# A streaming encoder layer on eight cores: last pool rows by a token-major product, later fourth rows, an earlier forget block and a new opening order

## The chip, the cores and the metric

The program runs on 8 cores of one Trainium2 chip (two dies of four cores). Each core does the same work on its own data, and no core waits for another. The metric is the device time of the slowest core, in microseconds (us); smaller is better. All rows of the profile below are of the slowest core of one profiled execution.

## The reference

One layer, for a long stream (8192 frames of 1024 channels per core) and for two short ones (2 x 32 frames per core, with a history):

```python
h = rmsnorm(x, g_pre_mix)
z = h @ w_in
u, zq, zf, zi, zg = jnp.split(z, [512, 1024, 1536, 2048], axis=-1)
u_ext = jnp.concatenate([pool_hist, u], axis=1)
y_pool = pool_mix(u_ext, n_valid, w_pool, pool_scale)   # window means over 2/4/8/16 frames minus the frame
new_pool = u_ext[:, -15:]                               # the last 15 rows of u: an output
q = silu(zq); fgate = lb + (1 - lb) * sigmoid(zf); kin = (1 - lb) * sigmoid(-zf)
S1, o = hgrn_run(S0, q, kin, zi, log(fgate))            # per head a 128x128 state, chunk by chunk
y_hg = rmsnorm(o, g_hg_norm) * silu(zg)
x = x + rmsnorm(concatenate([y_pool, y_hg]) @ w_out, g_post_mix)
h2 = rmsnorm(x, g_pre_ffn)
x = x + rmsnorm((silu(h2 @ w_gate) * (h2 @ w_up)) @ w_down, g_post_ffn)
return x, new_pool, S1
```

## The kernel before

**Tiles.** The stream is cut into 16 tiles of 512 frames, numbered 1 to 16; tile 0 is the pair of short streams (64 frames, "the sample"). The work is a list of small items, written as tuples, and every engine runs the same list from the front and does its share of each item. The place of an item in the list therefore sets the order on each engine, while the engines meet only at semaphores. No engine reorders anything: an instruction that waits holds all that stand behind it on its engine.

**Items.** N1S, N1R, N1C and N1T are the first norm of 128 rows (square sum on ScalarE, root on GpSimd, scaling on ScalarE, transpose on TensorE with the copy back on VectorE). W is one product with a block of `w_in`: eight matmuls of 512 columns; its kinds are u (pool input), q, f (forget gate), v, g (output gate). GA and GB make the decay of a head out of f (VectorE, with a product by q on GpSimd). NK, A, P, S, O, Q, OS, OY and TL are the chunk work of 128 frames, here called a quarter: A the masked scores, P the state updates of two chunks of 32 frames, S the state steps on VectorE with a cast on ScalarE, O and Q the outputs, OS and OY the head norm, TL the transpose. E is the pool's window mean: on GpSimd for tile 1, on VectorE afterwards. F is the product with `w_out`, FQ and FR its norm and the addition, N2S to N2T the second norm. G and U are the gate and up products, 22 pairs a tile, D the down products with DQ and DX. UH moves 16 columns of u to the front of their buffer.

**Order of the whole.** `plan_start` lists everything up to the first gate product: tiles 0 and 1 up to their second norm, and most of the W units of tile 2. Then for each tile p, `plan_a(p)` lists the G and U of tile p with the chunk work of tile p+1 and the first norm of tile p+2 put between them, and `plan_b(p)` the F of tile p+1 and the D of tile p with the W of tile p+2 between them.

**Weights.** Weights arrive in blocks of 1 MB in homes (four ring buffers, two halves of a row buffer, a part of the hidden buffer). `place_blocks` puts an LD or LR item where the home's last occupant was used for the last time. LD is a cast from float32 by GpSimd's DMA queue; it waits until the block that it replaces has been stored (ST). ST and LR are the store and the reload of the bf16 copy, both by SP's queue. LD, ST and LR thus stand in line with all else that GpSimd and SP do.

**Rows.** XL loads the four row groups of a tile by SP's queue. From tile 4 on they take the place of tile t-3, so SP waits there until those rows of y have been stored, which GpSimd's queue does in DX. UO stores the last pool rows: of tile 16 it takes them from the channel-major u (128 partitions by 15 columns), one DMA for each 128 channels, so each element is written by itself:

```python
if t == NT:
    h.activation(ufpT[:, i, :], bank(it)[:, 497:512], AF.Copy)
...
for g in range(4):
    h.dma_start(out=npp_d[:, g * 128:(g + 1) * 128].rearrange("r p -> p r"), in_=ufpT[:, g, :],
                allow_slow_non_contiguous=True).then_inc(S["st_misc"], 16)
```

The functions that the diff touches, with the line numbers of the profile:

## Time and profile before

| what | us |
|---|---|
| three timed runs | 2983.23, 3016.14, 3520.9 |
| the profiled execution | 2972.35 |
| its span on the slowest core, first to last instruction | 2970.6 |
| spans of the eight cores | 2950.6 to 2970.6 |

The profiled execution is 1.75 us longer than its span. The granted clock of TensorE, as a mean over the span, was 0.977 to 0.981 of full speed on all cores. In the rows, "issue" is time in which an engine waited for nothing that the profile shows, and a bracket names what ended the idle time before an instruction.

### The profile page before, as it was taken

How to read it: one execution, taken by the hardware profiler on the slowest of the kernel's cores; microseconds unless marked ns; L12 is line 12 of the kernel's file. 1: busy time of each engine (PE TensorE's matmuls, PEld its weight loads, DVE VectorE, ACT ScalarE, POOL GpSimd, SP SyncE). 2: the span in 40 equal slices, each digit the busy share in tenths (PEclk: the TensorE clock that was granted, in tenths of full speed). 3: DMA queues.
4: the chain of work that ended last, by engine and by line, in shares of the span. 5: the costliest groups of instructions: out<-in, count | busy, mean ns of one | idle time of the engine just before them, and what ended most of it. 6: DMA issues, size and time to landing. Idle time of an engine off the chain costs nothing.

```text
span 2970.6 us, 46630 instructions; the slowest of 8 cores (2950.6 to 2970.6 us)
## 1 busy us (share of the span) xinstructions
PE 2801.1 (94%) x15380; PEld 1286.3 (43%) x15380; DVE 1651.5 (56%) x2261; ACT 1015.2 (34%) x2276; POOL 508.9 (17%) x860
## 2 busy tenths in 40 slices
PE   5688997999999999999999999999999999995998
PEld 2334443444444444444444444444444444442443
DVE  4546456555665656566565755566575556653522
ACT  3543333333342333323333433333333333431311
POOL 2421111212121121112112121211212121210100
PEclk9799998999999999999999999999999999997999
DMA  9265589776656756566665756665675656669543
GB/s 200 93 116 126 139 210 231 196 234 175 219 151 187 205 165 221 155 229 162 201 188 165 216 166 216 158 226 151 186 217 168 212 165 218 160 186 90 166 171 110
DMA packets 263430, 531.20 MB, mean 179 GB/s; under 512 B 191648, under 2 KB 194558, under 8 KB 215964
## 3 DMA queue, kind: packets, MB, share of 16 engines
q1 hardware_dynamic: 249004, 462.16, 54.6%
q0 software_dynamic: 14192, 66.06, 9.3%
q8 instruction: 129, 2.11, 0.3%
q14 instruction: 105, 0.86, 0.1%
HBM read 458.07 MB, written 59.34 MB: 174 GB/s over the span
## 4 chain that ended last, share of the span: by engine, by line
PE 84%; DVE 5%; issue 3%; DMA 3%; ACT 2%; SPq 2%; POOL 1%; DVEq 0%; ACTq 0%; POOLq 0%
PE psum L934 35%; PE psum L948 20%; PE psum L809 11%; PE psum L919 8%; PE psum L815 7%; SPq L1509 1%; DVE S L1233 1%; PE psum L865 1%; DVE S L1236 1%; DMA ring<-wgu_s 1%; DVE hT L1290 1%; DMA y<-xb 1%; PE psum L890 1%; DVE yhg L1252 1%; DMA xb<-x 1%
## 5 line engine op out<-in xcount | busy, mean ns | idle before, releaser
L934 PE MATMUL psum<-actF,ring 128*128 128x512 bf16 x5568 | 1253.5, 381 | 44.5 <-DMA ring<-wgu_s 35.2
L934 PEld LDWEIGHTS psum<-actF,ring 128*128 128x128 bf16 x5568 | 528.3, 98 | 668.2 <-issue 56.4
L948 PE MATMUL psum<-ring,hT 128*128 128x512 bf16 x2816 | 654.3, 379 | 1.0 <-DVE hT L1290 1.0
L1290 DVE TENSOR_TENSOR hT<-sgate,psum 128x512 bf16<-128x512 bf16 x352 | 241.3, 686 | 466.4 <-PE psum L934 408.4
L948 PEld LDWEIGHTS psum<-ring,hT 128*128 128x128 bf16 x2816 | 274.9, 98 | 333.4 <-issue 4.1
L1097 ACT ACTIVATE sgate<-psum 128x512 bf16<-128x512 f32 (+1 forms) x374 | 212.6, 569 | 499.5 <-PE psum L934 490.5
L809 PE MATMUL psum<-actT,ring 128*128 128x512 bf16 x1472 | 350.3, 383 | 1.5 <-DVE actT L1155 1.5
L1048 ACT ACTIVATE Sbf<-S 128x512 bf16<-128x512 f32 x256 | 161.1, 629 | 435.4 <-DVE S L1236 435.1
L1339 POOL TENSOR_SCALAR stat<-stat 128x1 f32<-128x1 f32 (+1 forms) x260 | 83.2, 320 | 1272.7 <-ACT junk L1056 716.0
L815 PE MATMUL psum<-ring,actT 128*128 128x512 bf16 x1024 | 247.5, 387 | 3.8 <-DVE fb L1271 2.8
L1341 POOL TENSOR_TENSOR stat<-stat,cst 128x1 f32<-128x1 f32 (+1 forms) x260 | 220.6, 849 | 38.9 <-POOL stat L1339 0.6
L809 PEld LDWEIGHTS psum<-actT,ring 128*128 128x128 bf16 x1472 | 144.9, 99 | 178.1 <-issue 7.5
L1209 DVE RECIPROCAL fb<-tE 128x512 f32<-128x512 f32 (+1 forms) x68 | 216.5, 3184 | 8.0 <-DVE tE L1194 7.8
L919 PE MATMUL psum<-ring,yT 128*128 128x512 bf16 x960 | 209.6, 379 | 5.4 <-DVE hT L1290 5.4
L1236 DVE TENSOR_TENSOR S<-S,dec 128x512 f32<-128x512 f32 x256 | 178.8, 698 | 27.1 <-DVE S L1233 0.5
L1233 DVE TENSOR_TENSOR S<-S,psum 128x512 f32<-128x512 f32 x256 | 174.1, 680 | 8.9 <-PE psum L865 7.6
L1411 POOL TENSOR_TENSOR qf<-qf,tE 128x512 bf16<-128x512 bf16 x64 | 74.5, 1163 | 518.5 <-DVE tE L1194 494.9
L815 PEld LDWEIGHTS psum<-ring,actT 128*128 128x128 bf16 x1024 | 101.1, 99 | 128.7 <-issue 13.0
L919 PEld LDWEIGHTS psum<-ring,yT 128*128 128x128 bf16 x960 | 93.5, 98 | 119.9 <-issue 7.7
L1271 DVE TENSOR_TENSOR fb<-psum,gpm_bc 128x1024 f32<-128x1024 f32 (+1 forms) x65 | 79.5, 1223 | 105.8 <-ACT junk L1072 105.8
L1146 DVE SCALAR_TENSOR_TENSOR xn<-xb,stat,early 128x1024 bf16<-128x1024 f32 x56 | 71.7, 1280 | 113.6 <-DMA actF<-xn 113.6
L1309 DVE TENSOR_SCALAR stat<-stat 128x1 f32<-128x1 f32 (+1 forms) x65 | 13.8, 212 | 214.0 <-ACT junk L1105 213.0
(175 smaller groups left out, 2050.0 us busy)
## 6 DMA issues: line engine op xcount, KB each, us to landing
ring<-wgu_s SPq DMA_DIRECT2D x160, 1024.0 KB, 6.4
ring<-win_s SPq DMA_DIRECT2D x70, 1024.0 KB, 6.3
ring<-wdn_s SPq DMA_DIRECT2D x58, 1024.0 KB, 5.1
xb<-x SPq DMA_DIRECT2D x64, 512.0 KB, 10.3
y<-xb POOLq DMA_DIRECT2D x64, 512.0 KB, 4.5
ring<-wout_s SPq DMA_DIRECT2D x30, 1024.0 KB, 4.8
ring<-wdn_s SPq DMA_DIRECT2D x30, 768.0 KB, 6.0
ring<-w_gu POOLq DMA_DIRECT2D x14, 1024.0 KB, 11.0
```

Source lines behind the costliest of these rows:

```text
L809: ins = h.matmul(bank(it)[:, 0:T], sv[:, kc, i * 128:(i + 1) * 128], aT[:, kc, 0:T], start=(kc == 0), stop=(kc == 7))
L815: ins = h.matmul(bank(it)[0:P, :], aT[:, kc, i * 128:i * 128 + P], sv[:, kc, :], start=(kc == 0), stop=(kc == 7))
L919: ins = h.matmul(bank(it)[0:P, :], yT_of(t)[:, kc, j * 128:j * 128 + P], sv[:, kc, :], start=(kc == 0), stop=(kc == 7))
L934: ins = h.matmul(bank(it)[:, 0:T], sv[:, 0 if k == "G" else 1, kc, lo:lo + 128], actF_of(t)[:, kc, 0:T], start=(kc == 0), stop=(kc == 7))
L948: ins = h.matmul(bank(key)[0:P, :], hT_of(t)[:, fc, j * 128:j * 128 + P], sv[:, f, :], start=(fc == 0), stop=(fc == NFC - 1))
L1048: h.activation(Sbf[g % 4][:, :, :], S_out(t, j, c), AF.Copy).then_inc(S["s_bf"], 1)
L1097: h.activation(sgate[g % 2][:, 0:T], bank(it)[:, 0:T], AF.Silu).then_inc(S["g_evac"], 1)
L1209: h.reciprocal(tE2[:, 0:T], tE1[:, 0:T]).then_inc(S["gb_rec"], 1)
L1233: h.tensor_tensor(Sx, Sa, bank(("P", t, j, c)).rearrange("p (h v) -> p h v", h=4), ALU.subtract).then_inc(S["s_sub"], 1)
L1236: h.tensor_tensor(Sx, Sx, dec_of(t)[:, :, cg:cg + 1].to_broadcast([128, 4, 128]), ALU.mult).then_inc(S["s_mul"], 1)
L1290: h.tensor_tensor(hT_of(t)[:, fc, 0:T], sgate[g % 2][:, 0:T], bank(it)[:, 0:T], ALU.mult).then_inc(S["u_hm"], 1)
L1341: h.tensor_tensor(stat_of(t)[0:P, out:out + n], stat_of(t)[0:P, e:e + n], mhalf[0:P, 0:n], ALU.pow).then_inc(osem, 1)
```

## The change

Five things are edited.

1. The last 15 pool rows are computed a second time, token-major. A new item WT multiplies columns 497 to 511 of the normed rows of tile 16 with the whole u block (eight matmuls, 15 x 512 out), ScalarE copies the result to a buffer, and UO stores it with one DMA of 15 rows of 2 KB. The four small copies on ScalarE and the four element-wise DMAs go. WT and UO stand behind the last u unit; before, UO stood at the end of that stage. UO now waits for that copy.
2. XL of tile 4 moves from place 2 of `plan_a(2)` to place 12.
3. GpSimd issues the cast of the forget block first, then the identity, then the cast of the q block, and only then its memsets.
4. SP waits for the second cast before it loads the sample's rows, for the fourth before the sample's states, and for the fifth before the rows of tile 2. The fourth block is now u and the fifth g, as they are first used in that order.
5. `plan_start` is one written-out list. It has the same items; their order on every engine is new.

```diff
 def plan_start():
-    out = flat(norm1(1))
-    out += [f1[0], ("GA", 1, 0), f1[1], ("GB", 1, 0), f1[2], ("GA", 1, 1), ("N1S", 0, 0), ("N1R", 0, 0)]
...
+    return [
+        ("N1R", 1, 0), ("N1R", 1, 1), ("N1S", 1, 0), ("N1T", 1, 0), ("N1T", 1, 1), ("N1S", 1, 1), ("N1C", 1, 0),
...
+        ("W", 0, "u", 0), ("NK", 1, 0), ("S", 1, 0, 0), ("W", 0, "q", 1), ("A", 1, 0), ("P", 1, 0, 0), ("N1S", 2, 0),
+        ("W", 1, "v", 3), ("S", 1, 0, 1), ("P", 1, 0, 1), ("W", 0, "q", 2), ("O", 1, 0), ("W", 1, "g", 0),
...
+    ]
 def plan_a(p, NT):
-        side.setdefault(28 if p == 1 else 2, []).append(("XL", t2))
+        side.setdefault(28 if p == 1 else 12 if p == 2 else 2, []).append(("XL", t2))
 def plan_b(p, NT):
+            if wb == "u" and j == 3 and t2 == NT:
+                main += [("WT", t2), ("UO", t2)]
...
-    if withw and t2 == NT:
-        side.setdefault(len(main), []).append(("UO", t2))
 tensor_program:
+            elif k == "WT":
+                sv = weights(it).rearrange("p (k n) -> p k n", k=8)
+                rows_ready(q, it[1], 3)
+                take(it)
+                for kc in range(8):
+                    ins = h.matmul(bank(it)[0:15, :], actT_p[:, kc, 497:512], sv[:, kc, :], start=(kc == 0), stop=(kc == 7))
+                ins.then_inc(S["wt_full"], 1)
 scalar_program:
-                    if t == NT:
-                        h.activation(ufpT[:, i, :], bank(it)[:, 497:512], AF.Copy)
+            elif k == "WT":
+                q.wait_ge(S["wt_full"], 1)
+                q.wait_ge(S["n1_xd"], no("N1C", NT, 3) - n1c_pe)
+                h.activation(ufl, bank(it)[0:15, :], AF.Copy).then_inc(S["wt_evac"], 1)
 gpsimd_program:
+        load_cast(0)
         h.dma_start(out=ident[:, :], in_=cid_d).then_inc(S["ld_id"], 16)
+        load_cast(1)
         h.memset(hist, 0.0).then_inc(S["hist_zero"], 1)
 sync_program:
+        q.wait_ge(*landed(1))
         h.dma_start(out=xs_sb, in_=xs_d).then_inc(S["ld_xs"], 16)
+        q.wait_ge(*landed(3))
         for c in range(2):
             h.dma_start(out=S_s[c], in_=sh_d[c].rearrange("h k v -> k h v")).then_inc(S["ld_sh"], 16)
...
-                    if t > 3:
+                    if t == 2:
+                        q.wait_ge(*landed(4))
+                    elif t > 3:
...
-                    for g in range(4):
-                        h.dma_start(out=npp_d[:, g * 128:(g + 1) * 128].rearrange("r p -> p r"), in_=ufpT[:, g, :],
-                                    allow_slow_non_contiguous=True).then_inc(S["st_misc"], 16)
+                    q.wait_ge(S["wt_evac"], 1)
+                    h.dma_start(out=npp_d, in_=ufl).then_inc(S["st_misc"], 16)
```

TensorE in the first quarter of tile 1's chunk work, before: A and the first P (`psum<-qf,nkT`, `psum<-v_bf,nk`), then the four g units and a u unit, and only then the second P.

```order
L848 MATMUL psum<-qf,nkT 128x128 x4
L865 MATMUL psum<-v_bf,nk 128x128 x8
L815 MATMUL psum<-ring,actT 128x512 x32
L809 MATMUL psum<-actT,xb 128x512 x8
L865 MATMUL psum<-v_bf,nk 128x128 x8
L809 MATMUL psum<-hT,ring 128x64 x16
L876 MATMUL psum<-v_bf,attm 128x128 x4
L809 MATMUL psum<-actT,xb 128x512 x8
L837 MATMUL psum<-ident,nkT 128x128 x4
L890 MATMUL psum<-Sbf,qf 32x128 x12
```

The same place on TensorE now, where the xb halves hold the g block:

```order
L862 MATMUL psum<-qf,nkT 128x128 x4
L879 MATMUL psum<-v_bf,nk 128x128 x8
L822 MATMUL psum<-ring,actT 128x512 x8
L879 MATMUL psum<-v_bf,nk 128x128 x8
L816 MATMUL psum<-hT,ring 128x64 x8
L890 MATMUL psum<-v_bf,attm 128x128 x4
L822 MATMUL psum<-xb,actT 128x512 x8
L851 MATMUL psum<-ident,nkT 128x128 x4
L816 MATMUL psum<-hT,ring 128x64 x8
L822 MATMUL psum<-xb,actT 128x512 x8
L904 MATMUL psum<-Sbf,qf 32x128 x12
```

Between the two P of the quarter stands one product of 512 columns instead of five, and the g units have moved to both sides of O.

GpSimd before the first window mean (`fb<-uT`), before: all four products of the sample's gates (`hT<-hT,tE`; the last one and its copy are shown) and, ahead of them, the first head norm; behind the mean comes the head norm of the second quarter (`stat`, 128x4).

```order
L1411 TENSOR_TENSOR hT<-hT,tE 128x64
L1412 COPY dec_s<-tE 128x2
L1373 TENSOR_TENSOR fb<-uT 128x527
L1378 COPY cy<-fb 128x1
L1380 TENSOR_SCALAR fb<-fb 128x496
L1381 TENSOR_TENSOR fb<-fb,cst 128x16
L1384 TENSOR_TENSOR yT<-fb,uT 128x512
L1339 TENSOR_SCALAR stat<-stat 128x4
L1341 TENSOR_TENSOR stat<-stat,cst 128x4
L1373 TENSOR_TENSOR fb<-uT 128x527
```

The same place on GpSimd now:

```order
L1429 TENSOR_TENSOR hT<-hT,tE 128x64
L1430 COPY dec_s<-tE 128x2
L1391 TENSOR_TENSOR fb<-uT 128x527
L1396 COPY cy<-fb 128x1
L1398 TENSOR_SCALAR fb<-fb 128x496
L1399 TENSOR_TENSOR fb<-fb,cst 128x16
L1402 TENSOR_TENSOR yT<-fb,uT 128x512
L1355 TENSOR_SCALAR stat<-stat 128x4
L1357 TENSOR_TENSOR stat<-stat,cst 128x4
L1429 TENSOR_TENSOR hT<-hT,tE 128x64
```

The first window mean now stands behind the first of the sample's gate products and ahead of the first quarter's head norm; the other means follow one by one, with gate products and roots between them.

SP in the gate stage of tile 2, before: behind the two broadcasts of norm gains come the four row loads of tile 4, each with its wait for a store of y, and then a reload and a store of weights twice.

```order
L1462 DMA early<-g_pre_ffn 128x1024
L1493 DMA xb<-x 128x1024 [waits st_y1_0]
L1493 DMA xb<-x 128x1024 [waits st_y1_1]
L1493 DMA xb<-x 128x1024 [waits st_y1_2]
L1493 DMA xb<-x 128x1024 [waits st_y1_3]
L1451 DMA ring<-wgu_s 128x4096 [waits u_full]
L1445 DMA wgu_s<-ring 128x4096 [waits ld_cast0]
L1451 DMA ring<-wgu_s 128x4096 [waits u_full]
L1445 DMA wgu_s<-ring 128x4096 [waits ld_cast3]
L1485 DMA_TRANSPOSE yT<-yhg 128x4x128 [waits oy_done,f_full]
```

The same place on SP now:

```order
L1482 DMA early<-g_pre_ffn 128x1024
L1471 DMA ring<-wgu_s 128x4096 [waits u_full]
L1465 DMA wgu_s<-ring 128x4096 [waits ld_cast0]
L1471 DMA ring<-wgu_s 128x4096 [waits u_full]
L1465 DMA wgu_s<-ring 128x4096 [waits ld_cast3]
L1515 DMA xb<-x 128x1024 [waits st_y1_0]
L1515 DMA xb<-x 128x1024 [waits st_y1_1]
L1515 DMA xb<-x 128x1024 [waits st_y1_2]
L1515 DMA xb<-x 128x1024 [waits st_y1_3]
L1505 DMA_TRANSPOSE yT<-yhg 128x4x128 [waits oy_done,f_full]
```

The two reloads and two stores of weights have moved ahead of the four row loads; the transpose stays behind all of them.

## Rows read from the trace of the kernel before

**Rows 1.** The page: TensorE's busy time, and its busy tenths in 40 slices.
```profile
PE 2801.1 (94%) x15380; PEld 1286.3 (43%) x15380; DVE 1651.5 (56%) x2261; ACT 1015.2 (34%) x2276; POOL 508.9 (17%) x860
...
PE   5688997999999999999999999999999999995998
```

**Rows 2.** Waits of TensorE from 330 us on: total, times, longest.
```profile
PE psum L934 <- DMA ring<-wgu_s: 35.2, 1, 35.2
PE psum L876 <- DVE yhg L1252: 14.3, 1, 14.3
```

**Rows 3.** Timelines of SP and TensorE (start, us), and transfers, 2660 to 2780 us.
```profile
2665.70 41.97 SPq L1509 DMA_DIRECT2D npool_p<-ufpT  x4
2707.77 5.65 SPq L1451 DMA_DIRECT2D ring<-wgu_s  x3
...
2731.09 3.51 PE L934 MATMUL psum<-actF,ring 128*128 128x512 bf16 x8 [35.18 <-DMA ring<-wgu_s]
...
DMA packets 11522, 14.16 MB, mean 118 GB/s; under 512 B 9616, under 2 KB 9616, under 8 KB 10085
```

**Rows 4.** The chain that ended last, 380 to 480 us: start, us.
```profile
435.33 20.72 DMA y<-xb
```

**Rows 5.** Timelines of SP, GpSimd, TensorE and ScalarE, 430 to 500 us.
```profile
433.87 22.57 SPq L1493 DMA_DIRECT2D xb<-x  x4
...
469.51 0.54 POOL L1335 DMA_DIRECT2D ring<-w_gu  x1 [33.62 <-DMA wgu_s<-ring]
...
473.39 5.99 PE L934 MATMUL psum<-actF,ring 128*128 128x512 bf16 x16
...
479.65 3.63 PE L934 MATMUL psum<-actF,ring 128*128 128x512 bf16 x16
...
483.93 1.05 ACT L983 ACTIVATE junk<-xb 128x1024 bf16<-128x1024 f32 x1
```

**Rows 6.** Five stretches of the opening: busy us by engine, granted clock, DMA share, GB/s.
```profile
0.00:26.00 26.00, 4.05 (x32) 3.10 (x32) 5.52 (x10) 10.24 (x14) 11.30 (x30) 1.00 0.91 188
26.00:64.00 38.00, 29.48 (x153) 13.04 (x154) 23.20 (x17) 15.25 (x29) 6.04 (x10) 0.91 0.98 191
64.00:108.00 44.00, 33.04 (x260) 15.96 (x260) 28.38 (x53) 24.59 (x62) 16.14 (x26) 0.78 0.60 201
108.00:148.10 40.10, 23.50 (x166) 12.17 (x162) 17.79 (x29) 19.29 (x49) 17.49 (x28) 0.68 0.07 20
148.10:206.30 58.20, 47.74 (x230) 21.04 (x230) 20.19 (x20) 25.56 (x42) 12.77 (x27) 0.91 0.49 88
```

**Rows 7.** Waits of all engines, 26 to 206.3 us: total, times, longest.
```profile
PE psum L797 <- ACT xn L989: 16.0, 3, 6.3
...
DVE S L1233 <- PE psum L865: 7.6, 1, 7.6
...
PE psum L901 <- DVE yhg L1252: 6.8, 3, 4.0
...
PE psum L809 <- DVE fb L1271: 5.4, 2, 2.8
...
PE psum L815 <- DVE fb L1271: 2.8, 1, 2.8
```

**Rows 8.** Timelines of GpSimd and TensorE in the opening.
```profile
80.87 0.19 POOL L1339 TENSOR_SCALAR stat<-stat 128x4 f32<-128x4 f32 x1 [25.63 <-ACT junk L1056]
...
91.36 1.06 POOL L1373 TENSOR_TENSOR fb<-uT 128x527 f32<-128x527 bf16 x1
...
178.06 3.44 PE L809 MATMUL psum<-actT,xb 128*128 128x512 bf16 x8 [2.81 <-DVE fb L1271]
```

**Rows 9.** First loads: the chain, GpSimd's timeline, and issues with us to landing.
```profile
2.92 16.75 DMA xb<-x
...
4.46 1.60 POOL L1335 DMA_DIRECT2D ring<-w_in  x3 [0.57 <-POOL S L1349]
...
xb<-w_in POOLq DMA_DIRECT2D x1, 1024.0 KB, 40.5
```

More of the change, by code:

```diff
@@ L161, in plan_start @@
-    out += q0 + [("GB", 1, 3)] + v1 + w_units(0, "v") + [("WPT",)]
-    out += [("NK", 1, 0)]
-    subs = [sub_pieces(1, j) for j in range(4)]
-    n2 = norm1(2)
-    out += subs[0][0] + g1[0:2] + subs[0][1] + g1[2:4] + u1[0:1] + subs[0][3] + f0[0:2] + subs[0][5]
-    out += u1[1:2] + [("NK", 1, 1)] + subs[0][7] + subs[0][8] + subs[1][0] + u1[2:4]
-    out += subs[1][1] + [("OY", 1, 0), ("TL", 1, 0), ("GA", 0, 0), ("GB", 0, 0), f0[2], ("GA", 0, 1), ("GB", 0, 1), f0[3]]
-    out += subs[1][3] + [("GA", 0, 2), ("GB", 0, 2), ("GA", 0, 3), ("GB", 0, 3)] + w_units(0, "g") + w_units(0, "u")
@@ L181, in plan_start @@
-    side = {1: [("FQ", 1, 0)], 2: [("FR", 1, 0)], 4: [("FQ", 1, 1), ("N2S", 1, 0), ("FR", 1, 1)],
[4 rows of a table removed]
-    out += merge(main, side)
-    return out
+    return [
[32 rows of a table added]
+    ]
 def plan_a(p, NT):
@@ L273, in block_of @@
         return (("win", WB[it[2]]), max(it[1] - 1, 1))
+    if it[0] == "WT":
+        return (("win", 0), it[1] - 1)
     if it[0] == "F":
@@ L671, in evac_of @@
             return S["d_evac"], no("DQ", key[1], key[2], key[3])
+        if k == "WT":
+            return S["wt_evac"], 1
         if k == "WPT":
@@ L1351, in gpsimd_program @@
         for n in range(len(blocks)):
-            if ("LD", n) in first_loads:
+            if n > 1 and ("LD", n) in first_loads:
                 load_cast(n)
```

29 lines of the change are left out of this document (7 added, 22 removed), and 33 rows, old and new, of tables (pieces, side).

## The prediction

> **What bounds the kernel now.** I read the page first. TensorE is busy for 94% of the span, and its slices show where the other 6% lie: nearly all are 9, but the first four are 5, 6, 8 and 8, the seventh is a 7, the 37th a 5 and the last an 8 [rows 1]. So nothing in the long middle can be won by waiting less, and the change can only pay in the places that are not 9. Next I read TensorE's waits behind the opening [rows 2]: two single waits, one of 35.2 us and one of 14.3 us, hold most of what is lost there. Then I followed each back [rows 3 to 5], and last I cut the opening into five stretches at items that both kernels have [rows 6]: the first W at 26.0, the first A of tile 1 at 64, the fourth A at 108, the first F at 148.1 and the first gate product at 206.3 us. In these 206.3 us TensorE is busy for 137.8 us (the sum of the column), VectorE for 95.1, ScalarE for 94.9 and GpSimd for 63.8. No engine is full, so the opening is set by who waits for whom, which is what an order can move.
>
> **The last pool rows.** SP issues the four element-wise stores from 2665.70 on and is held in them for 41.97 us; 9616 packets of this stretch are under 512 B, and the four stores have 4 x 1920 elements, one packet each [rows 3]. The weight reloads stand behind them on SP, the first goes out at 2707.77, and TensorE, which had run out of gate weights, starts again at 2731.09 after 35.18 us [rows 3]. It then needs 3.51 us for eight matmuls; sixteen take 3.63 us when the clock is at its upper level [rows 5], so eight take 1.8, and the restart costs another 1.7. Now one store of 15 long rows is left, and SP goes on at once. Added are the eight matmuls of WT on TensorE's path: 512 columns each, so 1.8 us. The copy on ScalarE replaces four small ones and is covered by the products that follow. UO now waits for that copy; behind it on SP stand only reloads whose homes come free with later products. Sum: 35.2 + 1.7 - 1.8 = **35 us less**. The upper end is 36 (the matmuls of WT fill a gap). The lower end is 30: with the first reloads of the next stage bunched, the 5.65 us in which SP issued three of them [rows 3] would be waited for.
>
> **The fourth rows.** SP stands for 22.57 us in the four row loads of tile 4, because the last of them waits for a y store that took 20.72 us [rows 4, 5]. The store of a cast gate block stands behind them; GpSimd waits 33.62 us for that store before it may cast the next block [rows 5]; and behind that cast, on GpSimd, stands the root for a head norm. VectorE waits for the root, and TensorE for VectorE: the 14.3 us [rows 2]. The first sixteen matmuls after it take 5.99 instead of 3.63 us [rows 5], 2.4 more. Moved behind the two reloads and stores, the row loads hold none of them: the store can leave up to 22.6 us sooner, and the cast with it, more than the 14.3 us of the wait. Gain at most 14.3 + 2.4 = 16.7 us. What is late next is the moved load itself. ScalarE squares the first of these rows at 483.93 [rows 5], which would be 467 with the stall gone. At the worst SP reaches the loads when it was free of them before, 433.87 + 22.57 = 456.4, and if a load then needs as long as the y store of the same size, 20.7 us, it lands at 477, 10 us late, and ScalarE, in order, holds the gate evacuations behind it. So the gain lies between 6 and 16.7 us. I take **14**, near the upper end, because the stores of y that drew out that landing are then mostly done.
>
> **The opening.** From the first W to the first gate product the three parts took 38.0 (to the first A), 84.1 (to the first F) and 58.2 us, 180.3 in all [rows 6].
>
> To the first A: TensorE waits 6.3 us for the sample's scaled rows [rows 7], while f3, q2 and q3 stand behind the transpose. Now q2, q3 and a v unit stand ahead of it and the forget units come in step with the decay work on VectorE. 38.0 - 6.3 = 31.7. The floor is TensorE's busy 29.5 [rows 6].
>
> To the first F: VectorE waits 7.6 us for the second P of the first quarter [rows 7], which stood behind five products and now stands behind one. TensorE waits 16.0 - 6.3 = 9.7 us for scaled rows of tile 2 and 6.8 us for head norms [rows 7]. Both need a root on GpSimd, which stood behind window means: the first mean started at 91.36, after GpSimd had idled for 25.63 us before 80.87 [rows 8]. The means need only u units, and two of these now come ahead of the chunk work; the first mean stands ahead of the first head norm and fills that idle time. 84.1 - 7.6 - 9.7 - 6.8 = 60.0. These waits sit on different engines and some may overlap, so this is an estimate; the floor is VectorE's busy 28.4 + 17.8 = 46.2 us [rows 6], the ceiling the old 84.1.
>
> To the first gate product: TensorE waits 5.4 + 2.8 = 8.2 us for banks that VectorE empties [rows 7], and each of these three waits is followed by a W of about 3.4 us instead of 1.8 (the row at 178.06) [rows 8], 1.6 x 3 = 4.9 more. Products with free banks now stand between the F units. 58.2 - 8.2 - 4.9 = 45.1. The floor: of the busy 47.7 us the slow products' 4.9 go, which leaves 42.8.
>
> Sum 31.7 + 60.0 + 45.1 = 136.8, which is 43.5 less; by the floors it would be 29.5 + 46.2 + 42.8 = 118.5, 62 less. From the other side an order can also bring nothing. I keep 10 as the lower end, since the 7.6 and the 6.3 us hang on items that have plainly been moved, and some of it may come back as other waits.
>
> Before the first W, the rows of tile 1 set the end: the fourth row group was issued at 2.92 and took 16.75 us, and the first casts were issued from 4.46 on [rows 9]. The forget cast now starts about 3 us sooner, in front of the identity, which every transpose needs. Both can be 0, since the last rows gate the first W anyway, or up to 3 us. I take 1 us later. The Trainium skill, "DMA: Bandwidth & Descriptors", section "Queues, rings and completion order", says that each DMA engine takes turns between its queues, a packet from each. By that rule a cast begun 3 us sooner takes turns from the row loads 3 us longer, and the opening would gain 2 us less than I reckon. Rows 9 agree so far: the last row load, issued ahead of the first cast, took 16.75 us beside it. The new waits on SP take the sample's rows, the states and tile 2 out of that contest, and they cost nothing while those rows still come in time (see the rivals).
>
> The opening: 43.5 - 1 = **43 us less** (10 to 61).
>
> **The sum.** 35 + 14 + 43 = 92 us. The span goes from 2970.6 to 2879 us, the profiled execution from 2972 to 2880. The timed runs stand higher than the profiled one, the fastest by 0.4% (2983) and the middle one by 1.5% (3016); I scale to the fastest, 2880 x 2983/2972 = **2890 us**.
>
> **The rivals.**
> The opening's waits only change places. For it: in a fixed order each engine waits at its next item, and the new list brings tile 2's squares much nearer to the arrival of its rows. Against: the four removed waits have causes of their own. Gain 10 instead of 43: 2913 on the profiled scale.
> The fourth rows come late, for all four squares, and ScalarE pays what TensorE saved: the 14 are gone, 2894.
> The pool store still holds the weights, because UO's new wait for the copy holds SP and the reloads behind it: 35 back, 2915. Against: the copy follows eight matmuls, and the reload ahead of it waits for the same product.
> Slower than before: the rows of tile 2. SP now loads them only after the fifth cast, which before landed at about 7.1 + 40.5 = 48 us [rows 9], and ScalarE squares the first of them in the first quarter of the chunk work, at some 26 + 32 + 3 = 61 us; behind that square stand the casts of the states and the gate evacuations. Each us that the rows come later is one us for all. It makes the kernel slower from 92 us on, if the rows land after 153. Before, they shared the queue with the casts; 500 KB needed 16.75 us in the worst row that I have [rows 9], which gives 65. So a loss of some us is possible, one of 92 hardly.
>
> **How the numbers follow.** Forecast 0.56; waits change places 0.2; fourth rows late 0.1; pool store still holding 0.07; two of these at once 0.04; slower 0.03. About 2% (59 us) is what a measurement of this kernel can tell from no change. The forecast and late fourth rows clear it, waits that only change places (59 us) about half the time, the pool store (57 us) in some: faster 0.80, same 0.17, slower 0.03. Range: all upper ends give 36 + 17 + 61 = 114 less, 2858 on the profiled scale; 2862 leaves out the last few. The lower ends give 10 + 6 + 30 = 46 less, 2926 on the profiled scale and 2937 scaled to the fastest run; I go to 2945, as the middle run stood higher still.
>
> **What would show it.** No wait of TensorE over 5 us behind the opening, and SP out of the pool store within 1 us. No wait of the head norm in tile 2's gate stage; the square of tile 4's first rows without a wait for its load. The first W at 26 to 29, the first A at 58, the first F at 118 and the first gate product at 163 us. I am wrong if the gate product starts after 195, if ScalarE waits for rows of tile 2 or 4, or if a new wait of TensorE stands where the store of y or a cast now holds SP.

## The result, and the profile after

The changed kernel takes 2892.9 us in the median of four runs (2891.9 to 2895.0); its time stands to that of the kernel before as 0.9645 (95% interval 0.9554 to 0.9735), and when it was run again beside the kernel before, 0.9688 (0.9667 to 0.9708) and 0.9689 (0.9664 to 0.9714). It is faster by 3.1 to 3.5%. Its profiled execution took 2892.4 us with a span of 2890.7; before it was 2972 with 2970.6, so 79.9 us of the 92 forecast. In a part of the runs of either kernel some cores ran at a lower granted clock; spans averaged below leave out every core that lies more than 0.010 under the highest clock of its kernel. By these the changed kernel is 84 to 85 us shorter than the kernel beside it.

The page, whose busy digits answer to [rows 1]: the later 5 is gone, an 8 stands near where the 7 was, and the first four digits went from 5 6 8 8 to 5 9 8 8.
```profile
PE 2787.3 (96%) x15388; PEld 1281.8 (44%) x15388; DVE 1650.3 (57%) x2261; ACT 1013.0 (35%) x2273; POOL 508.5 (18%) x860
...
PE   5988989999999999999999999999999999999998
```
TensorE's waits from 165 us on (total, times, longest). Against [rows 2], the 35.2 us wait is gone without a successor, but where one of 14.3 stood there are now two, of 6.7 and of 8.1.
```profile
PE psum L948 <- DMA ring<-w_gu: 8.1, 1, 8.1
PE psum L890 <- DVE yhg L1268: 6.7, 1, 6.7
```
The pool store, on the timelines of SP and TensorE (start, us; answers to [rows 3]): SP spends 0.36 us in it where it spent 41.97, and the eight matmuls of WT take 1.89.
```profile
2605.47 3.87 SPq L1471 DMA_DIRECT2D ring<-wgu_s  x2
2609.75 0.36 SPq L1530 DMA_DIRECT2D npool_p<-early  x1
2619.48 25.18 SPq L1471 DMA_DIRECT2D ring<-wgu_s  x5
...
2607.04 1.89 PE L830 MATMUL psum<-ring,actT 128*15 128x512 bf16 x8
```
Tile 2's gate stage, on the timelines of SP, GpSimd and TensorE (answers to [rows 5]). The four row loads hold SP for 2.34 us instead of 22.57, and the store of the gate block leaves at 390.92, ahead of them. But GpSimd still stands 25.97 us for that store, and the head norm's root stands behind that cast. The last two lines are the time from issue to landing of such stores: before (two of them; GpSimd waited for the first, which is the shorter) and now.
```profile
390.92 0.69 SPq L1465 DMA_DIRECT2D wgu_s<-ring  x1
...
407.35 2.34 SPq L1515 DMA_DIRECT2D xb<-x  x4
...
415.08 0.54 POOL L1351 DMA_DIRECT2D ring<-w_gu  x1 [25.97 <-DMA wgu_s<-ring]
...
418.58 0.58 PE L890 MATMUL psum<-v_bf,attm 128*128 128x128 bf16 x4 [6.67 <-DVE yhg L1268]
418.96 5.74 PE L948 MATMUL psum<-actF,ring 128*128 128x512 bf16 x16
...
439.12 5.87 PE L948 MATMUL psum<-actF,ring 128*128 128x512 bf16 x16 [8.14 <-DMA ring<-w_gu]
```
```profile
DMA to landing us min/median/max: 11.4/14.8/18.2
```
```profile
DMA to landing us min/median/max: 23.6/23.6/23.6
```
The opening in the five stretches of [rows 6], now bounded by the first W at 33.60, the first A at 64.23, the fourth A at 99.42, the first F at 115.09 and the first gate product at 158.58 us (each row: stretch, length, busy us of TensorE, weight loads, VectorE, ScalarE and GpSimd, granted clock, DMA share, GB/s).
```profile
0.00:33.60 33.60, 4.05 (x32) 3.13 (x33) 5.59 (x10) 10.35 (x14) 11.27 (x30) 1.00 0.97 182
33.60:64.23 30.63, 28.36 (x157) 12.88 (x158) 22.40 (x19) 15.78 (x28) 6.54 (x13) 1.00 0.99 195
64.23:99.42 35.19, 29.75 (x260) 14.92 (x261) 28.59 (x51) 27.11 (x69) 20.30 (x32) 0.90 0.78 258
99.42:115.09 15.67, 15.19 (x145) 8.09 (x141) 13.14 (x18) 12.50 (x35) 10.96 (x15) 1.00 0.01 2
115.09:158.58 43.49, 43.49 (x248) 20.92 (x245) 24.09 (x29) 27.97 (x54) 15.26 (x30) 1.00 0.58 103
```
From the first W to the first gate product the time went from 180.3 to 125.0 us. TensorE's busy time there fell from 133.8 to 116.8 us for as many matmuls (809 and 810 records), and its idle time from 46.5 to 8.2. So 38.3 us are waits that went, and 17.0 are the same products at a higher granted clock, which was 0.68 to 0.91 in these stretches [rows 6] and is now 0.90 to 1.00. (1.00 is 2.4 GHz; figures between are means over time at that level and at 1.2 GHz, which shows as 0.50: in the kernel before, for one, from 468 to 475 us, at the end of TensorE's wait of 14.3 us.) The longest wait left there, which answers to [rows 7]:
```profile
PE psum L890 <- DVE yhg L1268: 2.0, 1, 2.0
```
Ahead of the first W the chain lost what the order did not: the fourth row group took 24.32 us where it took 16.75 [rows 9], and the first W came at 33.60.
```profile
2.92 24.32 DMA xb<-x
...
33.60 0.58 PE psum L816
```

### The profile page after: what moved, and what is told of

It reads as the page before. It is cut to its first block, busy times and chain, and to the rows that moved or that the text cites. A ratio compares the mean times of both kernels' runs of the same rounds, so it can differ in the third digit from the quotient of the medians.

```text
span 2890.7 us, 46646 instructions; the slowest of 8 cores (2880.8 to 2890.7 us)
## 1 busy us (share of the span) xinstructions
PE 2787.3 (96%) x15388; PEld 1281.8 (44%) x15388; DVE 1650.3 (57%) x2261; ACT 1013.0 (35%) x2273; POOL 508.5 (18%) x860
## 4 chain that ended last, share of the span: by engine, by line
PE 88%; DVE 4%; DMA 3%; issue 3%; ACT 2%; DVEq 0%; POOL 0%; SPq 0%; ACTq 0%; POOLq 0%
PE psum L948 37%; PE psum L962 21%; PE psum L816 11%; PE psum L933 8%; PE psum L822 7%; PE psum L879 1%; DVE S L1249 1%; DVE S L1252 1%; DMA xb<-x 1%; DMA ring<-w_gu 1%; DMA wgu_s<-ring 1%; DVE hT L1306 1%; PE psum L904 1%; DVE yhg L1268 1%; DMA ring<-w_down 1%
## 5 line engine op out<-in xcount | busy, mean ns | idle before, releaser
L816 PE MATMUL psum<-actT,ring 128*128 128x512 bf16 x1536 | 364.3, 381 | 1.5 <-DVE actT L1171 1.5
L822 PE MATMUL psum<-ring,actT 128*128 128x512 bf16 x960 | 226.8, 379 | 0.4 <-ACT v_bf L1021 0.4
L1252 DVE TENSOR_TENSOR S<-S,dec 128x512 f32<-128x512 f32 x256 | 180.3, 704 | 27.1 <-DVE S L1249 0.5
L822 PEld LDWEIGHTS psum<-ring,actT 128*128 128x128 bf16 x960 | 93.6, 98 | 112.5 <-issue 0.5
## 6 DMA issues: line engine op xcount, KB each, us to landing
xb<-x SPq DMA_DIRECT2D x64, 512.0 KB, 12.6
```

The lines of the kernel that those rows point to most:

```text
L816: ins = h.matmul(bank(it)[:, 0:T], sv[:, kc, i * 128:(i + 1) * 128], aT[:, kc, 0:T], start=(kc == 0), stop=(kc == 7))
L822: ins = h.matmul(bank(it)[0:P, :], aT[:, kc, i * 128:i * 128 + P], sv[:, kc, :], start=(kc == 0), stop=(kc == 7))
L1252: h.tensor_tensor(Sx, Sx, dec_of(t)[:, :, cg:cg + 1].to_broadcast([128, 4, 128]), ALU.mult).then_inc(S["s_mul"], 1)
```

## The experiments

Eighteen runs were made, each beside the kernel before; e5 and e16 are the changed kernel again, and e17 is e14 again. e1 to e4 shared a chip, and so did e5 to e8, e9 to e12, e13 to e15 and e16 to e18; differences between these groups hold a difference of chips as well. The table gives medians of eight cores for the first W and the first gate product of tile 1 (us; the stretches above end at the sample's, 0.46 us earlier), means of eight cores for TensorE's two waits in tile 2's gate stage (head norm, gate blocks), how much shorter the mean span was than that of the kernel before beside it, and the ratio of times with its interval. "After" is the changed kernel.

```text
kernel                         first W  gate   norm+blocks  shorter  ratio
before                          25.3   204.4   12.1 + 0.6
after                           33.4   158.7    5.5 + 1.4            0.9645 (0.9554-0.9735)
e1  before, pool store          25.0   210.0   12.2 + 0.3    34.6    0.9872 (0.9839-0.9904)
e2  before, new opening list    25.0   157.5   11.6 + 0.0    50.6    0.9838 (0.9800-0.9877)
e3  after, rows at place 2      33.1   158.8   11.6 + 0.2    81.2    0.9706 (0.9677-0.9735)
e4  after, casts back           24.5   157.3    5.2 + 0.6    87.1    0.9736 (0.9688-0.9783)
e5  after again                 32.9   158.4    3.6 + 0.9    83.7    0.9688 (0.9667-0.9708)
e6  e4 without SP's waits       24.6   157.5    4.9 + 2.7    85.2    0.9691 (0.9669-0.9714)
e7  after, few rows of tile 4   32.9   158.9    4.4 + 1.8    84.8    0.9717 (0.9670-0.9764)
e8  after, identity first       34.6   160.3    4.2 + 2.1    81.8    one run
e9  before, rows at place 12    24.7   206.9    3.4 + 1.1     5.6    0.9992 (0.9967-1.0017)
e10 e6, output casts later      24.8   156.1    4.7 + 1.2    87.5    0.9679 (0.9654-0.9705)
e11 after, root first           32.7   158.0    0.0 + 7.9    84.8    0.9702 (0.9672-0.9732)
e12 e10 and e11                 24.9   158.3    0.0 + 8.7    86.9    0.9684 (0.9661-0.9707)
e13 e6, states behind rows      24.7   154.5    4.7 + 1.2    86.6    0.9674 (0.9609-0.9740)
e14 e13, output casts later     25.6   153.8    4.8 + 0.4    88.8    0.9664 (0.9582-0.9746)
e15 after, few rows of y        32.9   159.2    0.1 + 6.1    80.0    0.9703 (0.9591-0.9816)
e16 after, a third time         33.3   158.6    4.3 + 0.8    85.4    0.9689 (0.9664-0.9714)
e17 e14 again                   25.1   153.4    4.7 + 1.7    91.6    0.9701 (0.9638-0.9765)
e18 e17, casts first            32.9   159.9    5.2 + 2.8    85.9    0.9693 (0.9670-0.9716)
```

### One part at a time

The pool store alone (e1) is the kernel before with WT, its copy and the single store.
```diff
-    if withw and t2 == NT:
-        side.setdefault(len(main), []).append(("UO", t2))
+            if wb == "u" and j == 3 and t2 == NT:
+                main += [("WT", t2), ("UO", t2)]
```


> The kernel before with the token-major product and its one store alone (WT, its copy, UO behind it); the opening, the place of the fourth rows and the order of the casts stay those of before. Theory (the prediction's term): the 35.2 us wait of TensorE and its slow restart go and 1.8 us of matmuls come, so 35 us less than before, 2948 if before takes 2983; SP is out of the store within 1 us and no wait of TensorE above 5 us stands in the last third. Rival 1 (reloads of the next stage bunch on SP behind the store): 30 us less, 2953, with a new wait of some 5 us for a weight load. Rival 2 (the store still holds the weights because SP now waits for the copy): no gain, 2983.

It came out 34.6 us shorter by the spans, and in the last third TensorE's longest wait is this one, which is not for a weight:
```profile
PE psum L949 <- DVE fb L1333: 3.9, 1, 3.9
```
The theory holds; neither rival shows. (TensorE's wait behind the old store was 25.0 to 35.2 us on the eight cores of the kernel before; the prediction read the longest.)

The opening's list alone (e2) is the kernel before with the new list and SP's three waits.
```diff
-    out = flat(norm1(1))
...
+    return [
+        ("N1R", 1, 0), ("N1R", 1, 1), ("N1S", 1, 0), ("N1T", 1, 0), ...
```


> The kernel before with the new list of the opening and the three waits of SP for casts that belong to it; the casts are issued behind the identity and the memsets as before, the store of the pool rows and the place of the fourth rows stay those of before. Theory A (the early cast is what delays the first W): first W at 26 to 28 us, first gate product about 125 us behind it (at 152), so some 55 us less than before, 2928 if before takes 2983. Theory B (the delay comes from the list or from SP's waits, not from the casts): first W again at about 33 us, gate product at about 158, 48 us less, 2935. Theory C (the opening's waits only change places): gain of 10 to 20 us, with new waits behind the opening.

The first W came at 25.0 and the first gate product at 157.5 us, and the spans were 50.6 us shorter. For the first W theory A is right. But the gate product comes no more than 1.2 us sooner than in the changed kernel, whose first W is 8.4 us later: 132.5 us lie between the two items here and 125.3 there (the differences of the table's medians). Something between them does not start sooner. Which move in the list removed which wait was not tried one by one.

The rows of tile 4 were moved back in the changed kernel (e3, shown), and moved alone in the kernel before (e9, the same line the other way round).
```diff
-        side.setdefault(28 if p == 1 else 12 if p == 2 else 2, []).append(("XL", t2))
+        side.setdefault(28 if p == 1 else 2, []).append(("XL", t2))
```


> The changed kernel with the rows of tile 4 loaded at place 2 of tile 2's gate stage again, where before had them; all else as changed. Theory A (the move only changed which wait holds TensorE): the 14 us wait behind the head norm is back, the two waits of 6.7 and 8.1 us in the changed kernel's stage are gone, and the time is within 3 us of the changed kernel's 2893. Theory B (the prediction's term, the move brings 14 us): 2907. Theory C (the move costs, since the late rows meet the y stores and weight stores): 2885 to 2890.

> The kernel before with the rows of tile 4 loaded at place 12 instead of 2, and nothing else changed: the term that the prediction put at 14 us, alone. Theory A (the store behind the row loads leaves sooner, but the full DMA engines then take twice as long over it, so the wait for the head norm shrinks from 12.6 us, the median of eight cores before, to 4 to 6 us and does not go): 6 to 7 us less than before. Theory B (the prediction's term): 14 us less, no wait for the head norm. Theory C (the wait only moves to a gate block): 0 to 2 us less.

Moved back, the head norm's wait is 11.6 us again, the other nearly gone, and the spans lose 2.5 to 4.2 us against e5 and e16, which ran on other chips. Alone, the move takes the two waits from 12.7 to 4.5 us and brings 5.6 us by the spans; the ratio of times (0.9967 to 1.0017) cannot tell that from nothing and allows 10 us at most. The length of the stage says it more sharply. From the first gate product of tile 2 to that of tile 3, in the mean of eight cores, the four kernels with the rows at place 2 (before, e1, e2, e3) need 186.1 to 186.7 us, and the sixteen profiles with them at place 12 need 179.8 to 185.7 us: 0.4 to 6.9 us less, 3.2 in the mean. So theory A of e9 came nearest, and the 14 us of the prediction are in none of these kernels.

### The first casts

e4 puts the first two casts back behind the memsets, e8 only the identity ahead of them.
```diff
-        load_cast(0)
         h.dma_start(out=ident[:, :], in_=cid_d).then_inc(S["ld_id"], 16)
-        load_cast(1)
+        load_cast(0)
+        load_cast(1)
```
(e8; in e4 both stand behind the memsets, in the loop over the blocks.)

> The changed kernel with the casts of the first two blocks issued behind the identity and the memsets again, as before; list, SP's waits, rows and pool store as changed. Theory A (a cast on the DMA queues beside the first rows and the identity delays them): the identity lands about 6 us after its issue instead of 15, the last row group after 17 us instead of 24, first W at 26 to 28 instead of 33.6, and 6 to 7 us less in all, 2886. Theory B (SP's waits or the list delay the first W, not the casts): first W stays at about 33 us, 2893. Theory C (the first W comes sooner, but the next casts then land later and the gain is waited for there): first W at 27, first A again at 64, 2893.

> The changed kernel with the identity issued ahead of the first two casts, and both casts still ahead of the memsets. Theory A (the casts beside the row loads are what delays the first W): the identity lands after about 6 us and the first transpose starts at 12 to 14 us, but the last row group still lands some 24 us after its issue and the first W starts at 32 to 34 us. Theory B (the identity behind the first cast is what delays it): the first W starts at 26 to 28 us.

In e4 the first W comes at 24.5 us, so the early casts cost 8.4 to 8.9 us there. In e8 the first transpose started at 12.6 us on four cores, and their first W came at 32.2 to 33.0 all the same; on the other four it started at 16.8 to 17.9 and the first W came at 36 to 38 (why was not followed). So the identity is not what delays it; the two casts beside the row loads are. Yet only 1.1 to 1.5 of these 8 us reach the first gate product (against e5, e16 and e3), and the spans are 1.7 to 3.4 us shorter (against e16 and e5): theory C of e4, though for another load than it named. What takes most of them back is a wait of ScalarE for the first rows of tile 2: 3.0 to 7.9 us on the eight cores of e4, none on those of the changed kernel. The shortest but one, on ScalarE's timeline:
```profile
64.58 1.06 ACT L997 ACTIVATE junk<-xb 128x1024 bf16<-128x1024 f32 x1 [3.71 <-DMA xb<-x]
```

### The rows of tile 2

In e4 SP issues these rows at 46.6 us, behind its wait for the fifth cast. e6 takes the waits out; e10 also casts the two output blocks later; e13 loads the states behind the rows; e14 does both.
```diff
-        q.wait_ge(*landed(1))
         h.dma_start(out=xs_sb, in_=xs_d).then_inc(S["ld_xs"], 16)
-        q.wait_ge(*landed(3))
-        for c in range(2):
-            h.dma_start(out=S_s[c], in_=sh_d[c].rearrange("h k v -> k h v")).then_inc(S["ld_sh"], 16)
...
-                    if t == 2:
-                        q.wait_ge(*landed(4))
...
                 if t == 2:
+                    for c in range(2):
+                        h.dma_start(out=S_s[c], in_=sh_d[c].rearrange("h k v -> k h v")).then_inc(S["ld_sh"], 16)
```
(e13; in e6 the two loads of the states stay where they were. In e10 and e14 the casts of blocks 5 and 6 stand at the second decay product of GpSimd.)

> The changed kernel with the first two casts behind the identity and the memsets, as before, and without SP's three waits for casts, so that the sample's rows, the states and tile 2's rows are issued at once, as before; list, rows of tile 4 and pool store as changed. Theory A (with the early casts taken back, what holds the opening is tile 2's rows, which SP issues only after the fifth cast has landed: ScalarE waited 3.7 us for them, to 64.6): that wait goes, the casts land within 2 us of where they did, the first gate product comes at 153 to 155 instead of 157, and the time is 3 us below the same kernel with the waits, 2878 to 2883. Theory B (the waits protect the casts and the first rows): the first W comes later than 27 us or TensorE waits for the forget block, and the gate product comes at 160 or later.

> The changed kernel with the first two casts behind the memsets and without SP's waits (as the run before this with tile 2's rows free), and with the casts of the two output blocks, whose first reader comes at about 95 us, issued behind the second decay product on GpSimd (about 45 us) instead of at 8 us. Theory A (the opening waits for tile 2's rows, which land at 64 to 66 us wherever SP issues them, because the bytes of seven casts share the DMA engines with them): the rows land 8 to 11 us sooner, ScalarE does not wait for them, the first gate product comes at 152 to 154 us instead of 157 to 158, and the time is 3 to 5 us less. Theory B (what follows the rows is set by VectorE and ScalarE in the chunk work): the wait of ScalarE goes, but the first gate product stays at 157 us. Theory C (the output blocks then come late): a wait of TensorE or VectorE for them at 95 to 115 us, gate product at 160 or later.

In e6 neither theory came true. SP issued the first of the four row loads at 6.27 us, yet ScalarE still waited 6.6 us for it, to 65.65. The first gate product came at 157.5 as in e4, so SP's waits for casts neither cost nor brought anything there. Here are SP's timeline and the time from issue to landing of the four:
```profile
6.27 25.31 SPq L1509 DMA_DIRECT2D xb<-x  x4
```
```profile
DMA to landing us min/median/max: 42.2/48.8/59.2
```
In e10, with two casts less beside them, ScalarE waited until 63.5 to 65.7 us again (theory A missed there too; the rows did not land sooner, and the gate product came at 156.1).

> The changed kernel with the first two casts behind the memsets, without SP's waits, and with the loads of the two states issued behind tile 2's rows instead of ahead of them. Theory A (the states' loads, which took 46 to 50 us to land beside the casts, hold the rows behind them on the same queue): tile 2's first rows land at 35 to 50 instead of 64 to 66 us, ScalarE's wait of 4.6 to 6.6 us for them is gone, the first gate product comes at 152 to 154 us instead of 157.5, and the time is 3 to 4 us below that of the same kernel with the states ahead. Theory B (the bytes of the seven casts hold the rows, not the states): the rows still land at 60 to 66 us, gate product at 157 us.

> The kernel of the run before this, and the casts of the two output blocks behind the second decay product on GpSimd. Theory A (states): as in the run before this, nothing more. Theory B (states and casts both): tile 2's rows land 5 us or more sooner than in the run before this, the first gate product at 152 to 154 us. Theory C (the chunk work itself sets the pace): no wait of ScalarE for the rows and the first gate product still at 156 to 158 us.

With the states behind them the same loads take 25.2 to 40.6 us, so all four are there by 48 on this core, ScalarE has no wait for them on any core, and the first gate product comes at 154.5, 3 us sooner. The same two views in e13:
```profile
4.02 3.50 SPq L1507 DMA_DIRECT2D xb<-x  x4
```
```profile
DMA to landing us min/median/max: 25.2/31.6/40.6
```
So it was the states ahead of the rows on SP's queue that held them (theory A of e13). Beside it, e14 adds 0.7 us at the gate product and 2 us by the spans, about what the runs of the changed kernel differ among themselves.

> The changed kernel as the yardstick beside the next two: 2889 to 2893 us, first gate product at 158 to 159 us.

> The changed kernel with the first two casts behind the memsets, no waits of SP for casts, the states loaded behind tile 2's rows and the two output blocks cast behind the second decay product. If what the run of this kernel showed holds on the same chip: first gate product 4 to 5 us sooner than in the changed kernel beside it (153.5 to 154.5), cores' spans 5 to 7 us shorter, 2882 to 2885 us. Rival: the gain was a difference of chips; then within 2 us of the changed kernel.

> The kernel of the run before this with the first two casts ahead of the identity and the memsets again. Theory A (the early cast's price was hidden only by tile 2's late rows): the first W comes at 33 instead of 25 us and now most of these 8 us reach the first gate product, which comes at 159 to 162 us, and the time is 5 to 8 us above that of the kernel beside it. Theory B (something else still covers it): first W at 33, gate product within 2 us of the kernel beside it.

On one chip, with tile 2's rows early, e17's first gate product comes 5.2 us sooner than the changed kernel's and its spans are 6.2 us shorter: this version is ahead of both kernels by the spans, though the ratio of its times, with its wide interval, cannot show 6 us. Casting first again (e18) brings the first W from 25.1 to 32.9 us, and now 6.5 of the 7.8 us reach the gate product and 5.7 the spans. The first W on TensorE's timeline, one core of e17 and of e18:
```profile
26.13 14.13 PE L816 MATMUL psum<-actT,ring 128*128 128x512 bf16 x54 [1.48 <-DVE actT L1171]
```
```profile
33.24 7.10 PE L816 MATMUL psum<-actT,ring 128*128 128x512 bf16 x23 [1.48 <-DVE actT L1171]
```

### What holds tile 2's gate stage

e7 cuts the loads of tile 4's rows (issued behind the store that GpSimd waits for), e15 the stores of tile 1's y (issued ahead of it), both to 8 of 128 rows, so 1.9 MB less each; the other rows are not loaded in e7 and not stored in e15. e11 puts the head norm's root ahead of the cast.
```diff
-                    h.dma_start(out=x_of(t, j), in_=x_d[r0:r0 + 128, :]).then_inc(ld_x[t % 3][j], 16)
+                    nr = 8 if t == 4 else 128
+                    h.dma_start(out=x_of(t, j)[0:nr, :], in_=x_d[r0:r0 + nr, :]).then_inc(ld_x[t % 3][j], 16)
```
```diff
             if k == "LD" and it not in first_loads:
+                if it == held:
+                    continue
                 load_cast(it[1])
...
                 rstd(t, os_at(t, j), 40 + os_at(t, j), 48 + os_at(t, j), 4, HEPS, S["os_e"], no(*it), S["os_rstd"])
+                if (t, j) == (3, 0):
+                    load_cast(held[1])
```


> The changed kernel once more, as the yardstick for the three runs beside it: 2892 us, cores between 2880 and 2893 us, first W at 33 us, first gate product at 158 to 159 us, and in tile 2's gate stage one wait of some 6.7 us for the head norm and one of some 8 us for a gate block.

> The changed kernel with the four loads of tile 4's rows cut to 8 of 128 rows each; what is computed for the rest of tile 4 is left on the rows of tile 1, so it is the load that is taken away and nothing else. Theory A (in tile 2's gate stage the DMA engines are full from 370 to 440 us, some 17 MB, and the store and the cast that TensorE waits for come when the bytes ahead of them are through, wherever SP issues them): 2 MB less are some 8 us at 240 GB/s, the waits of 6.7 and 8.1 us shrink to about half or less in sum, and the time falls by 6 to 9 us, to 2884. Theory B (the order on SP and GpSimd sets the two waits, not the bytes): both waits stay, time within 2 us of the changed kernel beside it.

> The changed kernel with one exchange on GpSimd: the root of tile 3's first head norm stands ahead of the cast that waits for the store of a gate block, not behind it. Theory A (TensorE waits for that root only because the cast in front of it waits for the store): the wait for the head norm in tile 2's gate stage, 4 to 5 us in the median of the cores, is gone, the cast is issued when it was, and the time falls by 4 us. Theory B (TensorE then stands as long before the gate blocks, since the bytes come when they come): the waits for gate blocks grow by as much, and the time stays within 1 us.

> The two edits of the two runs before this together (output blocks cast later, with free loads on SP, and the root ahead of the held cast). If both of their theories A hold: first gate product at 152 to 154 us, no wait for the head norm, 7 to 9 us less than the changed kernel, 2881 to 2884. If only one holds: 3 to 5 us less. If neither: the changed kernel's time, 2889 to 2893.

> The changed kernel with the four stores of tile 1's y cut to 8 of 128 rows each; the rest of tile 1's y is left out of the output, so some 1.9 MB of writes go, which stand ahead of the store of the gate block on the DMA engines. Theory A (in tile 2's gate stage the store that GpSimd waits for comes when the bytes ahead of it are through): the store takes 12 to 18 us instead of 23.6 and lands at 404 to 409, the waits of TensorE for the head norm and for gate blocks, 5 to 6 us in the median of the cores, fall to 2 or less, and the time falls by 3 to 6 us. Theory B (the bytes don't set it, the store alone is slow): the waits stay at 4 us or more, time within 1 us.

e7 shows no change that is clear of the noise against e5 beside it (84.8 and 83.7 us): the rows go out behind the store, and with them cut it still took 19.3 to 23.0 us to land. In e11 the head norm's wait is zero on all cores, and the waits for gate blocks are 7.9 us in the mean; the sum is no smaller than in the changed kernel (4.5 to 6.9 in its three runs), theory B. One core of e11, its waits and GpSimd's timeline: the root comes at 399, and the cast at 410.52, still late; on this core the store had taken 23.1 us to land, at 410.0, and TensorE had freed the block's home.
```profile
PE psum L948 <- DMA ring<-w_gu: 8.1, 2, 7.8
```
```profile
399.19 0.18 POOL L1355 TENSOR_SCALAR stat<-stat 128x4 f32<-128x4 f32 x1 [14.10 <-ACT junk L1072]
...
410.52 0.65 POOL L1351 DMA_DIRECT2D ring<-w_gu  x1 [9.97 <-PE psum L948]
```
e12 adds e10's opening and changes nothing more. e15 was between its theories: the store took 12.1 to 17.8 us on the eight cores instead of 21.1 to 24.5, and the head norm's wait vanished on seven of them. On the core shown the first of the two casts went out at 406, but the next cast waited for the next store, needed 30.0 us to land, and TensorE waited for it, to 453.71. By the spans e15 gained nothing (80.0 us). Its GpSimd and waits:
```profile
406.09 0.57 POOL L1351 DMA_DIRECT2D ring<-w_gu  x1 [16.55 <-DMA wgu_s<-ring]
423.49 0.64 POOL L1351 DMA_DIRECT2D ring<-w_gu  x1 [15.38 <-DMA wgu_s<-ring]
```
```profile
PE psum L948 <- DMA ring<-w_gu: 12.7, 1, 12.7
```
In every kernel with the rows at place 12 the two waits sum to 4.5 to 8.7 us, whichever of them is taken away. The stretches of the changed kernel show the DMA engines full there (the last but one column). They were about as full around the store in the kernel before: 0.89 to 1.01 on four cores from 445 to 470 us.
```profile
380.00:390.00 10.00, 10.00 (x57) 4.66 (x55) 7.16 (x14) 2.47 (x5) 3.40 (x6) 1.00 1.01 264
390.00:400.00 10.00, 9.77 (x69) 4.45 (x68) 5.80 (x9) 3.35 (x6) 0.00 (x0) 1.00 1.01 238
400.00:410.00 10.00, 10.00 (x63) 4.60 (x61) 5.81 (x9) 3.97 (x13) 0.00 (x0) 1.00 1.02 320
```
Whether fewer bytes in the casts themselves would end these waits was not tried and stays open.

## Why the prediction was right and wrong

**The pool store** held in its size and its mechanism: 35 forecast, 34.6 us alone, SP out in 0.36 us, WT 1.89 us for 1.8.

**The fourth rows** failed, at the step "I take **14**, near the upper end". Alone the move brought 5.6 us by the spans, in the changed kernel 2.5 to 4.2; on the profiled cores it brought nothing (see the sum). That SP would release the store some 20 us sooner was right: counted from the start of tile 2's gate stage (429.49 before, 382.70 now), the store was issued 19.8 us sooner. What failed is that the cast would leave as much sooner "with it". The store then took 23.6 us to land, where it had taken 11.4; on the eight cores it took 21.1 to 24.5 us, before 9.5 to 13.1. So the cast left only 7.6 us sooner, and the wait for the head norm fell by just that, from 14.3 to 6.7. The working had put a price on the rows' own landing and none on the store's. What was late next was a gate block: its cast took 23.8 us to land, and TensorE waited 8.1 us for it.

Why the store took longer is shown in part. The DMA share does not tell the two cases apart, since it was near 1 in both. What had been issued just ahead of the store counts: without 1.9 MB of y stores (e15) it took 12.1 to 17.8 us, while without 1.9 MB of rows behind it (e7) it took 19.3 to 23.0. What makes up the rest stays open.

The rival that ScalarE pays came true in a small part. ScalarE waits for tile 4's rows 0 to 0.8 us on the cores of the changed kernel, up to 5.6 when it ran again (e5), up to 5.2 in e9 and up to 8.4 in e11, and not at all in e3. But e7, where those loads are cut and this wait is gone on all cores, is only 1.1 us shorter than e5 beside it. So it is not where the missing 8 to 12 us went.

**The first W** failed, at the step "I take 1 us later": it came 8 us later. The working allowed 0 to 3 us, no more than the casts' head start; but the two casts took the DMA engines from the last row group for 7.6 us (24.32 for 16.75), some 2.5 times that head start. The Trainium skill, "DMA: Bandwidth & Descriptors", section "Queues, rings and completion order", has the engines alternate between queues packet by packet. The 2 us worked out from it in the prediction were in the right direction and too small as well.

**The opening** came near its 43 us: 45.7 by the medians (204.4 to 158.7), with the late first W in it; two further kernels with the old opening (e1, e9) reach the gate product at 210.0 and 206.9, by which it is 48 to 51. Its parts were less near. Of the working's 43.5 us, 38.6 were waits and 4.9 slow products; measured were 38.3 of TensorE's idle time and 17.0 of its busy time, and 7.6 were lost ahead of the first W. That the two sums of waits agree is in part luck, as 7.6 of the 38.6 are a wait of VectorE. By legs, 31.7, 60.0 and 45.1 us were forecast, and 30.6, 50.9 and 43.5 came. The step that failed is the clock's share: it was counted only where a product stood behind a named wait, while every product of the legs at 0.68 to 0.91 gained. The price of the late first W was hidden: 6.5 us of it show as soon as tile 2's rows are early (e18 against e17), and 1.1 to 1.5 while they are late.

**The rivals.** Waits that only change places did not decide the opening. They did decide the fourth rows, for which the prediction gave no rival of that kind. The slower case, tile 2's rows late, was there as a mechanism: 1.9 to 8.1 us of ScalarE's wait on the cores of the kernels whose first W was early and whose rows were not (e2, e4, e6, e10, e12), far from the 92 that would have mattered.

**The sum.** 92 us were forecast; 80 were measured on the profiled executions, and 84 to 85 by the mean spans. That 2890 lies so near 2892.9 is luck, and owed to the scaling: the kernel before has timed runs 11 us above its profiled one, the changed kernel has not (2892.4 profiled, 2892.9 in the median). On the profiled scale the 2880 was 12 us too low, and the starts of the gate stages on the two profiled cores say where. Up to the first gate product 47.7 us were gained, 4.7 more than forecast. Tile 1's gate stage and what follows it, which the working left alone, lost 0.9. The same for tile 2, where the fourth rows are, lost 0.8 instead of gaining 14. All that stands behind, where the pool store is, gained 33.9, 1.1 less than forecast. Alone, the three parts add up to 90.8 us by the spans (e1, e2, e9); together and without the early casts (e4) they make 87.1, which is within the noise of such sums.

**The signs.** Right: SP out of the store, the first F near 118 (115.1), the first gate product near 163 (158.6), no wait of ScalarE for tile 2's rows in the changed kernel. Missed: the first W (33.6 for 26 to 29), with it the first A (64.2 for 58), the two waits of more than 5 us in tile 2's gate stage, and on some cores the squares of tile 4's rows, which did wait for their loads. That last wait is also one of the signs by which the prediction said that it would be wrong.

## What to carry to other kernels

Before a stall on one queue is counted as a gain, read the DMA share of the stretch. Where it is at 1, price the landing and not only the issue: ask what is issued just ahead of the transfer, and which block is late next. Here an issue 19.8 us earlier brought the cast behind it 7.6 us forward. A delay at the start is worth only what the next late arrival lets through, so price both, and expect the hidden one to appear when what covers it is removed. And when waits leave a stretch whose granted clock is below 1, count the products in it at the higher clock too.

## What the runs showed of the hardware

Order inside one DMA queue counted for far more than the time of issue. Tile 2's rows, issued from 6.3 us on behind two loads of 256 KB, took up to 59.2 us to land (e6); issued from 4.0 on ahead of them, at most 40.6 (e13); issued from 46.6 on, at most 20.0 (e4), so the first of them was there at the same 64 to 66 us as in e6. SP also needed 25.31 us to issue the four loads behind the two, and 3.50 ahead of them. The Trainium skill, "DMA: Bandwidth & Descriptors", section "Queues, rings and completion order", says that each engine consumes a queue's descriptors in the order of its ring. The runs e6 and e13 agree. Two weight casts that started 2 to 3 us sooner delayed the last row group by 7.6 us. A 1 MB store took 9.5 to 13.1 us to land on the eight cores of the kernel before and 21.1 to 24.5 in the changed kernel, with a DMA share near 1 around it in both.
